# Forgetting attention with keys on partitions: maxima spread in one pass, row sums of seven heads inverted and spread through DRAM

## The chip, the cores and the metric

The kernel runs on one core of one Trainium2 chip. The metric is the device time of one execution in microseconds. The kernel before takes 2967.46 us (median of 3 runs, 2966.86 to 2971.1). TensorE (PE) multiplies, VectorE (DVE), ScalarE (ACT) and GpSimd (POOL) work elementwise, SyncE (SP) issues all the DMAs, in the order of its program, and waits on semaphores between them.

## The reference, cut to what matters

A step of a two-layer encoder: 1024 prompt frames and 32 new ones, width 1024. In each layer the mixer has two groups of heads, a sliding-window attention and a forgetting attention of 8 heads of 64; then comes an MLP. The change touches the forgetting attention over the prompt, and nothing else that takes time:

```python
F = jnp.cumsum(logf, axis=1)
s = jnp.einsum('bqhd,bkhd->bhqk', qi, k).astype(jnp.float32) * SCALE
s = s + Fi[..., None] - Fk[:, :, None, :]
s = jnp.where(kpos[None, :] <= qpos[:, None], s, -jnp.inf)
p = jax.nn.softmax(s, axis=-1)
return jnp.einsum('bhqk,bkhd->bqhd', p.astype(v.dtype), v)
```

Everything is fp32. The kernel splits each operand of the large products into a high part, rounded to the type fp32r (one pass of TensorE), and a low rest, and adds three products (high x high, high x low, low x high). Matmuls of plain fp32 operands are used for transposes and for small spreads.

## The kernel before

The program for each engine is written out by hand, layer by layer, with semaphores between the engines; every engine works its own list in order. `build` holds one block per engine.

The forgetting attention of a layer goes head by head (n = 0 to 7, and a short ninth round for what trails). A head has 12 steps p. Steps 0 to 7 are the key blocks of the second half of the queries (J = 1), steps 8 to 11 those of the first half (J = 0), as `c_piece` (line 356) says; a piece has 512, 384, 256 or 128 queries. Keys lie on partitions, queries along the free axis.

In each step TensorE does, in this order (loop at line 2097):

- `row_scores` (1973): a piece of the next head's scores with queries on partitions. VectorE takes its maximum (`fox_max`, 1519), and this is what frees one of two PSUM banks for the row scores two steps on. Head 7 has none of these, since there is no next head; head 0 does those of head 1 in pairs.
- `key_scores` (2036): the scores of this head's key block. ScalarE takes the exponential (`fox_exp`) and rounds it to the high part (`fox_hi`), VectorE or GpSimd makes the low part (`pt_lo_`, `pt_lo`; steps 1, 3, 5, 8, 10 are GpSimd's).
- `products` (2053): the three products with the values, four steps behind (LAG). The value tile holds 64 columns of ones beside the 64 value columns, so half of the 128 output rows are the row sums.

At fixed steps small things stand between these:

- `spread` (1995): the maxima lie on the query partitions, one column per block of 128. Four fp32 matmuls against the identity turn them into a row of 512, repeated over 64 output rows; ScalarE copies one of those rows into the stack `q2` (`max_row`, 1007), which the key scores of the same half wait for.
- `fox_raw` (1051) on ScalarE copies the finished output of a half, value rows and sum rows together, out of PSUM into a free part of `qf` or `kf` (`raw_out`, 384).
- `sum_columns` (2074): four fp32 matmuls with one moving column (128 x 1) bring the row of sums of a half onto partitions; VectorE inverts it there (`inverse`, 1577, on 128 x 4); `sum_spread` (2084) is four fp32 matmuls of 128 columns that turn it into a row again, repeated over 64 rows of PSUM; VectorE multiplies (`o_norm`, 1583). These follow one head late: at steps 1, 2 and 3 of the next head for J = 1, at 5, 7 and 8 for J = 0.
- `fox_o_hi` (ScalarE) and `o_lo` (GpSimd) split a finished pair of heads for the output projection.

SP's list for this stage (lines 505 to 537): before head n+2 can start, `load_set(n + 2)` copies the set of that head, two small rows from DRAM and two 256 KB copies within SBUF, after GpSimd's key copy; then `load_adas` brings two blocks of 1 MB of the adaLN weights, which TensorE multiplies in step 3 of the next head. The last of these is issued in head 4. When head 5's key scores are done, the caches of the new frames are loaded (lines 527 to 530, five DMAs, 1.1 MB), then the first block of `w_out`; the other three after head 7. ScalarE splits the first block at step 7 of head 7 (`split_hi`, 1086), VectorE at step 10. After the ninth round TensorE transposes the loaded caches (2129) and goes on with the output projection.

## Time and profile before

| | |
|---|---|
| median of 3 runs | 2967.46 us |
| profiled execution | 2964.09 us, span of the core 2962.3 us |
| granted TensorE clock, mean | 0.986 |
| PE busy | 2851.0 us, 96% |
| DVE, ACT, POOL busy | 1307.8, 981.0, 262.2 us |
| DMA queue, share of 16 engines | 21.1% |
| forgetting attention, heads 0 to 7 | about 397 to 593 us of the span in layer 0, and once more in layer 1 |

Busy times of matmuls are those of single pipelined records, so a group of short matmuls passes faster than the count times the mean; the distance from start to start in the timeline tells what it costs in the stream. A line number is that of the kernel before. "PEld" is the weight load that goes with a matmul. Offsets below are from a head's first matmul.

### The profile page before, as it was taken

What the parts mean: (1) busy time and instruction counts of PE and PEld (TensorE: products, weight loads), DVE (VectorE), ACT (ScalarE), POOL (GpSimd) and SP (SyncE); (2) the same over time, 40 slices, a digit from 0 to 9 for tenths busy, and PEclk for the clock granted to TensorE, in tenths of its full rate; (3) what the DMA queues carried; (4) which work ended last, traced back from release to release, by engine and by line L of the source; (5) the groups of instructions that cost most, each with busy time, mean ns of one, the idle gap of its engine ahead of it and who ended that gap; (6) DMA issues with size and microseconds to landing.
All of it is one profiled execution on the core that took longest, in us unless ns stands there. A gap on an engine that the chain in (4) does not pass through costs nothing. (4 is left out here: it accounts for less than half of the span.)

```text
span 2962.3 us, 47327 instructions
## 1 busy us (share of the span) xinstructions
PE 2851.0 (96%) x19353; PEld 2671.9 (90%) x19353; DVE 1307.8 (44%) x2431; ACT 981.0 (33%) x1978; POOL 262.2 (9%) x201
## 2 busy tenths in 40 slices
PE   6999899999999999999999997999999999999997
PEld 5999767798999999999989986777989999999997
DVE  3136765526433333333462477554173333333335
ACT  4215645625222112211242275455251122111222
POOL 0000134301000000000000002442010000000000
PEclk8999899999999999999999999999999999999999
DMA  8200143132211111111313003322221111111121
GB/s 300 72 33 31 37 137 108 40 125 78 87 58 43 57 57 57 53 60 57 114 68 101 26 9 101 108 80 75 88 88 58 43 42 56 44 42 42 42 82 64
DMA packets 142070, 211.78 MB, mean 71 GB/s; under 512 B 8928, under 2 KB 94992, under 8 KB 141392
## 3 DMA queue, kind: packets, MB, share of 16 engines
q1 hardware_dynamic: 141920, 209.66, 21.1%
q8 instruction: 108, 1.77, 0.2%
q14 instruction: 42, 0.34, 0.0%
HBM read 170.45 MB, written 31.00 MB: 68 GB/s over the span
## 5 line engine op out<-in xcount | busy, mean ns | idle before, releaser
L1747 PE MATMUL ps<-hh,wh 128*128 128x352 f32 x2112 | 691.1, 327 | 12.4 <-DVE wl L1263 11.0
L1749 PE MATMUL ps<-hh,wl 128*128 128x352 f32 x2112 | 680.1, 322 | 0.0
L1748 PE MATMUL ps<-hl,wh 128*128 128x352 f32 x2112 | 678.5, 321 | 0.0
L1747 PE MATMUL ps<-uh,wh 128*128 128x352 f32 x1536 | 500.2, 326 | 4.1 <-DVE modn L1699 2.6
L1748 PE MATMUL ps<-ul,wh 128*128 128x352 f32 x1536 | 493.0, 321 | 0.0
L1749 PE MATMUL ps<-uh,wl 128*128 128x352 f32 x1536 | 493.0, 321 | 0.0
L1747 PEld LDWEIGHTS ps<-hh,wh 128*128 128x128 f32 x2112 | 397.3, 188 | 18.4 <-DVE wl L1263 11.0
L1748 PEld LDWEIGHTS ps<-hl,wh 128*128 128x128 f32 x2112 | 398.4, 189 | 1.3
L1749 PEld LDWEIGHTS ps<-hh,wl 128*128 128x128 f32 x2112 | 397.4, 188 | 0.0
L739 ACT ACTIVATE wh<-raw 128x2048 fp32r<-128x2048 f32 (+1 forms) x86 | 164.4, 1911 | 579.0 <-PE ps L2191 579.0
L1712 DVE TENSOR_TENSOR y<-ps,y 128x352 f32<-128x352 f32 x336 | 172.9, 522 | 351.7 <-PE ps L1749 351.5
L1263 DVE TENSOR_TENSOR wl<-raw,wh 128x2048 fp32r<-128x2048 f32 (+1 forms) x86 | 198.1, 2303 | 226.2 <-ACT wh L739 226.2
L1747 PEld LDWEIGHTS ps<-uh,wh 128*128 128x128 f32 x1536 | 288.7, 188 | 6.6 <-DVE ul L1678 4.0
L1673 DVE TENSOR_TENSOR u_t<-r_t 128x352 f32<-128x352 f32 x192 | 100.8, 525 | 437.0 <-ACT r_t L1192 434.6
L1748 PEld LDWEIGHTS ps<-ul,wh 128*128 128x128 f32 x1536 | 289.0, 188 | 0.5
L1749 PEld LDWEIGHTS ps<-uh,wl 128*128 128x128 f32 x1536 | 288.1, 188 | 0.0
L1192 ACT ACTIVATE r_t<-ps 128x352 f32<-128x352 f32 x192 | 88.9, 464 | 510.4 <-PE ps L1749 510.4
L1747 PE MATMUL ps<-wh,hh 128*128 128x256 f32 (+1 forms) x720 | 208.4, 289 | 0.0
L1748 PE MATMUL ps<-wl,hh 128*128 128x256 f32 (+1 forms) x720 | 204.3, 284 | 0.0
L1749 PE MATMUL ps<-wh,hl 128*128 128x256 f32 (+1 forms) x720 | 203.3, 282 | 0.0
L723 POOL TENSOR_TENSOR sq<-sq 128x1408 f32<-128x1408 f32 x7 | 22.5, 3216 | 1682.8 <-ACT sq L802 1639.5
L1031 ACT ACTIVATE pt<-ps 128x512 f32<-128x512 f32 x192 | 94.0, 491 | 174.2 <-PE ps L2050 117.7
(285 smaller groups left out, 4374.2 us busy)
## 6 DMA issues: line engine op xcount, KB each, us to landing
ada_v<-w_ada SPq DMA_DIRECT2D x32, 1024.0 KB, 6.9
raw<-w_up SPq DMA_DIRECT2D x32, 1024.0 KB, 5.1
raw<-w_down SPq DMA_DIRECT2D x32, 1024.0 KB, 4.9
raw<-w_in SPq DMA_DIRECT2D x12, 1024.0 KB, 6.6
x_kept<-xr SPq DMA_DIRECT2D x6, 1408.0 KB, 9.6
xf<-x_kept SPq DMA_DIRECT2D x2, 4224.0 KB, 13.4
x_kept<-xf SPq DMA_DIRECT2D x6, 1408.0 KB, 5.8
xr<-x_kept SPq DMA_DIRECT2D x2, 4224.0 KB, 13.2
```

The costliest lines, as they stand in the source:

```text
L723: pool.tensor_tensor(sq[:, 0:4, 0:CH], sq[:, 0:4, 0:CH], sq[:, 4:8, 0:CH], ALU.add).then_inc(sm("sum_ok"), 1)
L739: return act.activation(out, in_, ACT.Copy, **kw)
L1031: act.activation(pt[g % RING][:, 0:N], ps[:, 2 + g % 2, 0:N], ACT.Exp).then_inc(sm("fs_exp"), 1)
L1192: act.activation(r_t[q % 2][:, :], ps[:, q % 4, 0:CH], ACT.Relu).then_inc(sm("u_relu"), 1)
L1263: dve.tensor_tensor(wl[slot(l, n)][:, 0:w], raw[slot(l, n)][:, 0:w], wh[slot(l, n)][:, 0:w].bitcast(F32), ALU.subtract).then_inc(sm("w_lo" ...
L1673: dve.tensor_tensor(u_t[q % 2][:, :], r_t[q % 2][:, :], r_t[q % 2][:, :], ALU.mult).then_inc(sm("u_sq"), 1)
L1712: dve.tensor_tensor(y[:, kt, cs], ps[:, DB[last][q], 0:CH], y[:, kt, cs], ALU.add).then_inc(sm("d_add"), 1)
L1747: pe.matmul(out, w_hi, m_hi, start=start and k == 0, stop=False)
L1748: pe.matmul(out, w_hi, m_lo, start=False, stop=False)
L1749: return pe.matmul(out, w_lo, m_hi, start=False, stop=stop and k == nk - 1)
```

## The change

Four things are changed.

1. `spread` reads `nmx` and the identity as fp32r, and writes 128 output rows instead of 64. For this VectorE writes a rounded identity `identr` at the start; the plain `ident` is now a view of it.
2. For heads 0 to 6 `sum_columns`, `inverse` on 128 x 4 and `sum_spread` go. Instead SP sends the row of sums to DRAM (`sums_out`, first DMA), reads it back as 32 x 16 (second DMA), VectorE inverts that, SP writes it to DRAM (`inverses_out`) and reads it back repeated over 64 rows (`inverses_in`) into a part of `kf` or `qf` that is free (`inv_out`), and `o_norm` multiplies two SBUF tiles. Head 7 keeps the way over TensorE.
3. The steps move. VectorE: `inverse` at steps 3 and 9 of the next head, `o_norm` at step 8 (J = 1) and at step 2 of the head after that (J = 0). `fox_o_hi` and `o_lo` of J = 0 move to the odd heads. `fox_raw` waits in each head from 1 on until the half two before it is normalised.
4. Semaphores are merged (`logf_ok` and `f_lo` into `lcum_ok` and `row_ok`) to make room for `fn_in` and `fb_in`.

The core of the diff:

```diff
-        ident = small("ident", [P, P], F32)
+        identr = small("ident", [P, P], F32R)
+        ident = identr[:, :].bitcast(F32)
...
-        nmx = small("nmx", [P, 2, 8], F32)
+        nmx = small("nmx", [P, 2, 8], F32R)
...
+        sd = nc.dram_tensor("s_rows", [2, 2, 512], F32, kind="Internal").ap()
...
+        def inv_out(n, J):
+
+            cs = slice(512 * J, 512 * J + 512)
+            return qf[:, n // 2, cs] if n % 2 else kf[:, max(n // 2, 1), cs]
...
+                def sums_out(n, J):
+
+                    h, i = n % 2, 2 * n + 1 - J
+                    r0 = 64 - 64 * h
+                    sp.wait_ge(sm("fu_ev"), l * 16 + i + 1)
+                    sp.dma_start(sd[0, i % 2:i % 2 + 1, :], raw_out(n, J)[r0:r0 + 1, :]).then_inc(sm("fn_in"), 16)
+                    sp.wait_ge(sm("fn_in"), (l * 14 + i) * 48 + 16)
+                    sp.dma_start(rs[:, i % 2, :], sd[0, i % 2, :].rearrange("(p f) -> p f", p=32)).then_inc(sm("fn_in"), 16)
+
+                def inverses_out(n, J):
+
+                    i = 2 * n + 1 - J
+                    sp.wait_ge(sm("fo_norm"), 2 * (l * 16 + i) + 1)
+                    sp.dma_start(sd[1, i % 2, :].rearrange("(p f) -> p f", p=32), ri[:, i % 2, :]).then_inc(sm("fn_in"), 16)
+
+                def inverses_in(n, J):
+
+                    h, i = n % 2, 2 * n + 1 - J
+                    if n == 0:
+                        sp.wait_ge(sm("fq_own"), l * 16 + 6)
+                        sp.wait_ge(sm("fk_lo"), l * 8 + 3)
+                    sp.wait_ge(sm("fn_in"), (l * 14 + i + 1) * 48)
+                    dst = inv_out(n, J)[64 * h:64 * h + 64, :]
+                    sp.dma_start(dst, sd[1, i % 2:i % 2 + 1, :].broadcast_to([64, 512])).then_inc(sm("fb_in"), 16)
+
                 sp.wait_ge(sm("fz_ok"), 7 * (l + 1))
-                for n in range(6):
-                    load_set(n + 2)
+                load_set(2)
+                sp.wait_ge(sm("ada_mm"), NB1 + l * NB2 + 3)
+                load_adas(3)
+                for n in range(1, NH_F):
+                    sums_out(n - 1, 1)
+                    if n < 6:
+                        load_set(n + 2)
+                    inverses_out(n - 1, 1)
                     if n < 5:
                         sp.wait_ge(sm("ada_mm"), NB1 + l * NB2 + n + 3)
                         load_adas(n + 3)
+                    inverses_in(n - 1, 1)
+                    if n == 7:
+                        wait_apart(sp, ("const_in", 80), ("fc_mm", l * FL + 7 * HP))
+                        load_w(l, W_WO0, a["w_out"][l1, :, 0:256].rearrange("l (k p) n -> p (l k) n", p=P))
+                    sums_out(n - 1, 0)
+                    inverses_out(n - 1, 0)
+                    inverses_in(n - 1, 0)
...
-                wait_apart(sp, ("const_in", 80), ("fc_mm", l * FL + 7 * HP))
-                for b in range(4):
-                    if b == 1:
-                        sp.wait_ge(sm("fc_mm"), (l + 1) * FL)
+                sp.wait_ge(sm("fc_mm"), (l + 1) * FL)
+                for b in range(1, 4):
...
+                        if n >= 3 and n % 2 == 1:
+                            pool.wait_ge(sm("fo_lo"), l * 7 + n - 2)
...
+                    if n >= 3 and n % 2 == 1:
+                        o_lo(n // 2 - 1, 0)
+                    pt_lo(n, 8)
+                    pt_lo(n, 10)
                     if n >= 2 and n % 2 == 0:
                         o_lo(n // 2 - 1, 1)
-                    pt_lo(n, 8)
-                    if n >= 2 and n % 2 == 0:
-                        o_lo(n // 2 - 1, 0)
-                    pt_lo(n, 10)
                 o_lo(3, 1)
...
-                    if n == 3:
-                        act.wait_ge(sm("fo_norm"), 2 * (l * 2 * NH_F + 4))
+                    if n >= 1:
+                        act.wait_ge(sm("fo_norm"), 2 * (l * 2 * NH_F + i - 1))
                     copy(raw_out(n, J), ps[:, 6 + i % 2, :]).then_inc(sm("fu_ev"), 1)
...
-                        if n >= 2 and n % 2 == 0 and p in (4, 9):
-                            fox_o_hi(n // 2 - 1, 1 - p // 9)
+                        if n >= 2 and n % 2 == 0 and p == 9:
+                            fox_o_hi(n // 2 - 1, 1)
+                        if n >= 3 and n % 2 == 1 and p == 3:
+                            fox_o_hi(n // 2 - 1, 0)
                         if n == 7 and p == 7:
                             split_hi(l, W_WO0)
+                fox_o_hi(3, 0)
...
-            dve.tensor_copy(cb[:, 0:P], ident[:, :])
+            dve.tensor_copy(cb[:, 0:P], iload[:, :])
+            dve.tensor_copy(identr[:, :], iload[:, :])
...
                 def inverse(n, J):
 
                     i = 2 * n + 1 - J
-                    dve.wait_ge(sm("fsc_mm"), 2 * (l * 2 * NH_F + i) + 1)
-                    dve.reciprocal(rinv[:, i % 2, :], ps[:, 4, 0:4]).then_inc(sm("fo_norm"), 1)
+                    if n == NH_F - 1:
+                        dve.wait_ge(sm("fsc_mm"), 4 * l + 2 * (1 - J) + 1)
+                        dve.reciprocal(rinv[:, i % 2, :], ps[:, 4, 0:4]).then_inc(sm("fo_norm"), 1)
+                    else:
+                        dve.wait_ge(sm("fn_in"), (l * 14 + i) * 48 + 32)
+                        dve.reciprocal(ri[:, i % 2, :], rs[:, i % 2, :]).then_inc(sm("fo_norm"), 1)
 
                 def o_norm(n, J):
 
                     j, t, h, r, other = parts(n)
                     i = 2 * n + 1 - J
-                    dve.wait_ge(sm("fsc_mm"), 2 * (l * 2 * NH_F + i) + 2)
-                    dve.tensor_tensor(qf[r, t, 512 * J:512 * J + 512], ps[r, 4, :], raw_out(n, J)[r, :], ALU.mult).then_inc(sm("fo_norm"), 1)
+                    if n == NH_F - 1:
+                        dve.wait_ge(sm("fsc_mm"), 4 * l + 2 * (1 - J) + 2)
+                        inv = ps[r, 4, :]
+                    else:
+                        dve.wait_ge(sm("fb_in"), (l * 14 + i + 1) * 16)
+                        inv = inv_out(n, J)[r, :]
+                    dve.tensor_tensor(qf[r, t, 512 * J:512 * J + 512], raw_out(n, J)[r, :], inv, ALU.mult).then_inc(sm("fo_norm"), 1)
...
+                        if n == NH_F and p == 0:
+                            o_norm(n - 2, 0)
+                        if n == NH_F and p in (1, 5):
                             inverse(n - 1, 1 - p // 5)
-                        if n and p in (3, 8):
+                        if n == NH_F and p in (3, 8):
                             o_norm(n - 1, 1 - p // 8)
+                        if 2 <= n < NH_F and p == 2:
+                            o_norm(n - 2, 0)
+                        if 1 <= n < NH_F and p in (3, 9):
+                            inverse(n - 1, 1 - p // 9)
+                        if 1 <= n < NH_F and p == 8:
+                            o_norm(n - 1, 1)
...
-                        ins = pe.matmul(ps[0:64, 5, x * P:(x + 1) * P], nmx[:, n % 2, 4 * J + x:4 * J + x + 1].broadcast_to([P, 64]), ident[:, :],
+                        ins = pe.matmul(ps[:, 5, x * P:(x + 1) * P], nmx[:, n % 2, 4 * J + x:4 * J + x + 1].broadcast_to([P, P]), identr[:, :],
...
-                        if n and p in (1, 5):
+                        if n == NH_F and p in (1, 5):
                             sum_columns(n - 1, 1 - p // 5)
-                        if n and p in (2, 7):
+                        if n == NH_F and p in (2, 7):
                             sum_spread(n - 1, 1 - p // 7)
```

What this does to the lists of three engines. First TensorE in steps 1 to 3 of head 1. `ps<-ident,nmx` is the maxima's spread, `k,q` and `k2,q2` scores of head 2 (L1989, L1990) and of head 1 (L2047, L2048), `pth`, `ptl`, `fvh` the products. Before:

```order
L2070 MATMUL ps<-pth_125,fvl 128x384
L2080 MATMUL ps<-ident,qf 128x1 [waits fo_norm,fu_ev]
L2080 MATMUL ps<-ident,qf 128x1 x3
L1989 MATMUL ps<-k_123,q_120 128x448 [waits fs_nm]
L1990 MATMUL ps<-k2c,q2c_117 128x448
L2047 MATMUL ps<-q_119,k_122 128x512 [waits fs_exp]
L2048 MATMUL ps<-q2b,k2b 128x512
L2070 MATMUL ps<-pth_126,fvh 128x256 [waits ft_lp]
L2070 MATMUL ps<-ptl_130,fvh 128x256
L2070 MATMUL ps<-pth_126,fvl 128x256
L2089 MATMUL ps<-ident,rinv 64x128 [waits fo_norm]
L2089 MATMUL ps<-ident,rinv 64x128 x3
```

Now, the same place:

```order
L2141 MATMUL ps<-pth_127,fvl 128x384
L2060 MATMUL ps<-k_125,q_122 128x448 [waits fs_nm]
L2061 MATMUL ps<-k2c,q2c_119 128x448
L2118 MATMUL ps<-q_121,k_124 128x512 [waits fs_exp]
L2119 MATMUL ps<-q2b,k2b 128x512
L2141 MATMUL ps<-pth_128,fvh 128x256 [waits ft_lp]
L2141 MATMUL ps<-ptl_132,fvh 128x256
L2141 MATMUL ps<-pth_128,fvl 128x256
L2060 MATMUL ps<-k_125,q_122 128x448 [waits fs_nm]
L2061 MATMUL ps<-k2c,q2c_119 128x448
```

The sum columns (L2080) and the inverse's spread (L2089) are gone; scores and products follow one another.

SyncE in head 1, from the set of head 3 on (`k2a`, `q2a`, `k`, `q` the set, `ada_v` the adaLN blocks). Before:

```order
L493 DMA k2a<-f_rows 2x1024 [waits fq_own]
L494 DMA q2a_116<-f_rows 2x1024
L495 DMA q2a_116<-q_118 64x1024
L496 DMA k_121<-k_121 64x1024
L502 DMA ada_v_184<-w_ada 128x4x512 [waits ada_mm]
L502 DMA ada_v_185<-w_ada 128x4x512
```

Now, with the sums of head 0 ahead of it:

```order
L531 DMA s_rows<-qf 1x512 [waits fu_ev]
L533 DMA rs<-s_rows 32x16 [waits fn_in]
L503 DMA k2a<-f_rows 2x1024 [waits fq_own]
L504 DMA q2a_118<-f_rows 2x1024
L505 DMA q2a_118<-q_120 64x1024
L506 DMA k_123<-k_123 64x1024
L539 DMA s_rows<-ri 32x16 [waits fo_norm]
L512 DMA ada_v_186<-w_ada 128x4x512 [waits ada_mm]
L512 DMA ada_v_187<-w_ada 128x4x512
L549 DMA kf<-s_rows 64x512 [waits fn_in,fk_lo,fq_own]
L531 DMA s_rows<-qf 1x512 [waits fu_ev]
L533 DMA rs<-s_rows 32x16 [waits fn_in]
```

The set stands behind the first two transfers of the sums, the inverses' way out behind the set, the adaLN blocks ahead of the inverses' way in, and the sums of the other half behind that.

VectorE in steps 8 to 11 of head 1 (`nmx` a maximum, `ptl` a low part, `qf<-` the normalisation). Before:

```order
L1524 TENSOR_REDUCE nmx<-ps 128x1 [waits fa_mm]
L1567 TENSOR_TENSOR ptl_131<-pt_102,pth_127 128x128 [waits ft_hi]
L1588 TENSOR_TENSOR qf<-ps,qf 64x512 [waits fsc_mm]
L1524 TENSOR_REDUCE nmx<-ps 128x1 [waits fa_mm] x2
L1567 TENSOR_TENSOR ptl_129<-pt_100,pth_125 128x384 [waits ft_hi]
L1524 TENSOR_REDUCE nmx<-ps 128x1 [waits fa_mm]
```

Now:

```order
L1577 TENSOR_REDUCE nmx<-ps 128x1 [waits fa_mm]
L1620 TENSOR_TENSOR ptl_133<-pt_104,pth_129 128x128 [waits ft_hi]
L1650 TENSOR_TENSOR qf<-qf,kf 64x512 [waits fb_in]
L1577 TENSOR_REDUCE nmx<-ps 128x1 [waits fa_mm]
L1638 RECIPROCAL ri<-rs 32x16 [waits fn_in]
L1577 TENSOR_REDUCE nmx<-ps 128x1 [waits fa_mm]
L1620 TENSOR_TENSOR ptl_131<-pt_102,pth_127 128x384 [waits ft_hi]
```

The normalisation of step 8 now waits for a DMA (`fb_in`), and the reciprocal, from step 5, stands at step 9 between two maxima and waits for one as well (`fn_in`).

## Rows read from the trace of the kernel before

**Rows 1.** The page, part 1: span; busy us, share, instructions of each engine.

```profile
span 2962.3 us, 47327 instructions
PE 2851.0 (96%) x19353; PEld 2671.9 (90%) x19353; DVE 1307.8 (44%) x2431; ACT 981.0 (33%) x1978; POOL 262.2 (9%) x201
```

**Rows 2.** Windows of heads 2 and 7: length, busy of each engine, PE clock, DMA.

```profile
445.80:471.90 26.10, 26.10 (x216) 20.71 (x216) 14.81 (x28) 14.59 (x33) 13.44 (x10) 1.00 0.33 102
574.00:593.00 19.00, 18.14 (x112) 14.46 (x111) 6.85 (x14) 15.17 (x33) 6.22 (x7) 1.00 0.19 58
```

**Rows 3.** Groups of instructions by line and shape, both layers: busy us, mean ns.

```profile
L2089 PE MATMUL ps<-ident,rinv 128*64 128x128 f32 x256 | 34.9, 279 | 1.8 <-DVE rinv L1581 1.8
L2003 PE MATMUL ps<-ident,nmx 128*64 128x128 f32 x256 | 34.8, 279 | 0.0
L2080 PE MATMUL ps<-ident,kf 128*128 128x1 f32 x128 | 15.4, 241 | 1.4 <-ACT kf L739 1.4
```

**Rows 4.** Timeline of TensorE, end of head 1 and head 2: start, duration us.

```profile
445.73 0.28 PE L2070 MATMUL ps<-pth,fvl 128*128 128x128 f32 x1
445.85 0.44 PE L1989 MATMUL ps<-k,q 128*128 128x512 f32 x1
...
460.11 0.39 PE L2070 MATMUL ps<-pth,fvl 128*128 128x512 f32 x1
460.34 0.95 PE L2080 MATMUL ps<-ident,kf 128*128 128x1 f32 x8
461.15 0.39 PE L1989 MATMUL ps<-k,q 128*128 128x320 f32 x1
...
464.00 0.40 PE L2070 MATMUL ps<-pth,fvl 128*128 128x512 f32 x1
464.32 1.09 PE L2089 MATMUL ps<-ident,rinv 128*64 128x128 f32 x8
465.34 0.50 PE L1989 MATMUL ps<-k,q 128*128 128x512 f32 x1
465.68 0.40 PE L1990 MATMUL ps<-k2a,q2a 68*128 68x512 f32 x1
...
468.34 1.09 PE L2003 MATMUL ps<-ident,nmx 128*64 128x128 f32 x8
469.35 0.44 PE L2070 MATMUL ps<-pth,fvh 128*128 128x384 f32 x1
```

**Rows 5.** DMA issues: count, KB each, median us from issue to landing.

```profile
s_fox_v<-vf SPq DMA_DIRECT2D x2, 64.0 KB, 7.3
...
s_fox_k<-ko SPq DMA_DIRECT2D x2, 64.0 KB, 1.6
cvs<-cache_swa_v SPq DMA_DIRECT2D x2, 64.0 KB, 4.2
...
ident<-consts SPq DMA_DIRECT2D x1, 64.0 KB, 1.9
```

**Rows 6.** Head 2's set load (timeline) and adaLN blocks (tile `ada_v`, 455 to 460).

```profile
455.95 0.26 SPq L493 DMA_DIRECT2D k2b<-f_rows  x1
L502 SPq DMA_DIRECT2D ada_v<-w_ada x2: 593/970/1346, 457.7 to 458.3; - x2
DMA to landing us min/median/max: 6.4/7.4/8.4
```

**Rows 7.** Timeline of VectorE in step 8 of head 2.

```profile
467.94 0.69 DVE L1588 TENSOR_TENSOR qf<-ps,kf 64x512 f32<-64x512 f32 x1
```

**Rows 8.** Timelines of SyncE and TensorE around head 7.

```profile
550.05 0.40 SPq L527 DMA_DIRECT2D ckf<-cache_fox_k  x1
573.86 22.17 SPq L415 DMA_DIRECT2D raw<-w_out  x3
...
600.53 1.09 PE L2129 MATMUL ps<-ident,ckf 128*128 128x128 f32 x8
```

More of the change, by code:

```diff
@@ L134, in build @@
         q2b = at("q2b", [P, SEQ], F32R, o)
+        rs = at("rs", [32, 2, 16], F32, dz + 2 * SLOTW * 4 + 8192)
+        ri = at("ri", [32, 2, 16], F32, dz + 2 * SLOTW * 4 + 8320)
         pt = [at(f"pt{i}", [P, 512], F32, sz + i * 2048) for i in range(RING)]
@@ L227, in build @@
         cload = at("cload", [P, 3 * P], F32, dz)
+        iload = at("iload", [P, P], F32, dz + 3 * P * 4)
         ps = nc.alloc_psum_tensor("ps", [P, 8, 512], F32)
         xd = nc.dram_tensor("x_kept", [P, KT, TOK], F32, kind="Internal").ap()
+        sd = nc.dram_tensor("s_rows", [2, 2, 512], F32, kind="Internal").ap()
         fd = nc.dram_tensor("f_rows", [NH_F, 2, SEQ], F32, kind="Internal").ap()
@@ L397, in _ @@
         def _(sp):
-            for n_, t in enumerate((ident, onesd, tri)):
+            for n_, t in enumerate((iload, onesd, tri)):
                 sp.dma_start(t[:, :], a["consts"][:, n_ * P:(n_ + 1) * P]).then_inc(sm("const_in"), 16)
@@ L464, in _ @@
                 sp.dma_start(a["s_fox_v"][l1, :, :].rearrange("l p n -> (l p) n"), vf[NEWP:P, TT, :]).then_inc(sm("out_v"), 16)
-                sp.wait_ge(sm("logf_ok"), l + 1)
+                sp.wait_ge(sm("lcum_ok"), 9 * l + 1)
                 sp.dma_start(a["p_fox_logf"][l1, :, :].rearrange("l (i p) n -> p (l i) n", p=P), logf[:, 0:TT, :]).then_inc(sm("side_out"), 16)
@@ L474, in _ @@
                     sp.dma_start(dst(n_ + "_swa_v"), vs[r0:P, i, :]).then_inc(sm("out_v"), 16)
-                sp.wait_ge(sm("f_lo"), 2 * (l + 1))
+                sp.wait_ge(sm("row_ok"), 5 * (l + 1))
                 sp.dma_start(fd, frow[:, :, :].bitcast(F32)).then_inc(sm("f_kept"), 16)
@@ L1333, in first_coefs @@
                 dve.tensor_scalar(lcs[:, 0, :], lc[:, 0, :], float(D), None, ALU.mult).then_inc(sm("row_ok"), 1)
-                dve.wait_ge(sm("row_ok"), 3 * l + 2)
+                dve.wait_ge(sm("row_ok"), 5 * l + 2)
                 dve.scalar_tensor_tensor(out=lcs[:, 1, :], in0=lc[:, 1, :], scalar=float(D), in1=lcs[:, 0, :], op0=ALU.mult, op1=ALU.add).then_inc(sm("row_ok"), 1)
@@ L1434, in _ @@
                         dve.scalar_tensor_tensor(out=logf[:, :, :].rearrange("p i h -> p (i h)"), in0=fg[:, :, :].rearrange("p i h -> p (i h)"),
-                                                 scalar=0.0, in1=fga[:, :, :].rearrange("p i h -> p (i h)"), op0=ALU.min, op1=ALU.subtract).then_inc(sm("logf_ok"), 1)
+                                                 scalar=0.0, in1=fga[:, :, :].rearrange("p i h -> p (i h)"), op0=ALU.min, op1=ALU.subtract).then_inc(sm("lcum_ok"), 1)
                         dve.memset(lcum[:, 0, :], 0.0).then_inc(sm("lcum_ok"), 1)
-                        dve.wait_ge(sm("logf_ok"), l + 1)
+                        dve.wait_ge(sm("lcum_ok"), 9 * l + 1)
                     if u == U_KV + 1 and 1 <= i < TT:
-                        dve.wait_ge(sm("lcum_ok"), l * TT + i)
+                        dve.wait_ge(sm("lcum_ok"), l * 9 + 1 + i)
                         dve.scalar_tensor_tensor(out=lcum[:, i, :], in0=logf[:, i - 1, :], scalar=float(D), in1=lcum[:, i - 1, :],
@@ L1527, in fox_max @@
                         dve.tensor_tensor(nmx[:, n % 2, 4:8], nmp[:, n % 2, :, 0], nmp[:, n % 2, :, 1], ALU.min).then_inc(sm("fs_nm"), 1)
-                dve.wait_ge(sm("row_ok"), 3 * l + 1)
+                dve.wait_ge(sm("row_ok"), 5 * l + 1)
                 row_max(0)
@@ L1751, in _ @@
             pe.wait_ge(sm("const_in"), 80)
+            pe.wait_ge(sm("cb_ok"), 1)
             pe.transpose(ps[:, 7, 0:16], crow[:, :], ident[0:16, 0:16]).then_inc(sm("c_tr"), 1)
@@ L1830, in ko_transposes @@
                     else:
-                        pe.wait_ge(sm("f_lo"), 2 * l + i + 1)
+                        pe.wait_ge(sm("row_ok"), 5 * l + i + 4)
                     t0 = i * P if i < TT else TAIL
@@ L1837, in cumulate @@
                 def cumulate():
-                    pe.wait_ge(sm("logf_ok"), l + 1)
-                    pe.wait_ge(sm("lcum_ok"), (l + 1) * TT)
+                    pe.wait_ge(sm("lcum_ok"), 9 * l + 1)
+                    pe.wait_ge(sm("lcum_ok"), (l + 1) * 9)
                     for i in range(TT):
@@ L2019, in _ @@
                         scores(2)
-                        pe.wait_ge(sm("f_lo"), 2 * (l + 1))
+                        pe.wait_ge(sm("row_ok"), 5 * (l + 1))
                         pe.wait_ge(sm("ko_ev"), (l + 1) * (TT + 1))
@@ L2117, in _ @@
                             products(n - 1, HP + p - LAG)
-                        if n and p in (1, 5):
+                        if n == NH_F and p in (1, 5):
                             sum_columns(n - 1, 1 - p // 5)
-                        if n and p in (2, 7):
+                        if n == NH_F and p in (2, 7):
                             sum_spread(n - 1, 1 - p // 7)
                 pe.wait_ge(sm("cache_in"), (l + 1) * 80)
-                pe.wait_ge(sm("row_ok"), 3 * (l + 1))
+                pe.wait_ge(sm("row_ok"), 5 * l + 3)
                 pe.wait_ge(sm("fs_exp"), (l + 1) * FL)
```

3 lines of the change are left out of this document (2 added, 1 removed).

## The prediction

> **What bounds the kernel now.** I read the page's busy times first [rows 1]: TensorE is busy 2851.0 of 2962.3 us, and no other engine reaches half, so work taken from TensorE shortens the run wherever nothing else arrives late. Then the windows over the forgetting attention [rows 2]: in head 2 TensorE is busy in all of its 26.10 us, VectorE in 14.81, ScalarE in 14.59. In head 7, which has no row scores of a next head beside it, TensorE is busy 18.14 of 19.00 us, but ScalarE 15.17: that head has little to give. The list of lines [rows 3] shows what is touched. Each fp32 matmul leaves two records: the inverse's spreads (4 matmuls per head and query half, 16 halves, 2 layers, so 128 matmuls) are 256 records, the maxima's as many, and the sum columns 256 too, 128 of them on kf. The timeline of TensorE in head 2 [rows 4] gives what each costs in the stream, which is not the 279 or 241 ns of one pipelined record.
>
> **What is removed.** A block of sum columns starts at 460.34 and the next matmul at 461.15: 0.81 us, and that next one is about 0.08 late to its successor, so 0.89. A block of inverse spreads starts at 464.32 and ends at 465.34 (1.02); 0.32 instead of the usual 0.23 us passes ahead of it (464.00 to 464.32, against 460.11 to 460.34), and the 512-column matmul behind it takes 0.34 instead of 0.23 (465.34 to 465.68): 1.21. A pair costs 2.10 us. Fourteen pairs a layer go (heads 0 to 6). Twelve of them stand in heads 1 to 6, where TensorE has no gap: 12 x 2.10 = 25.2 us a layer. The two that stood in head 7 are taken up below.
>
> **The maxima's spread.** It starts at 468.34 and the next matmul at 469.35, 1.01, with some 0.2 around it like the inverse's. The changed one is four one-pass matmuls of 128 columns, all 128 output rows. The nearest row is a 128-column matmul of that type, 0.12 us from start to start (445.73 to 445.85, [rows 4]): 4 x 0.12 + 0.09 for the change of type = 0.55, against 1.21 to 1.25: 0.7 saved. Bounds: no gain at all, if the pace stays that of the fp32 records, and 1.0, if four cost as little as one does now. I take 0.7. Of 16 a layer, 15 stand in heads 0 to 6: 10.5 us. The Trainium skill (FP8 and Floating Point Precision, TensorE Precision Notes) gives true fp32 four passes through the array; by that the new block would be a quarter of 1.01, 0.25, and 30 spreads would give some 6 us more. The 0.12 row speaks against it: a short matmul does not shrink in proportion, as its weight load stays.
>
> With 5.6 us less (two pairs, two spreads) a head would last 20.5 instead of 26.1 us (head 6, with no adaLN matmuls, still less). VectorE and ScalarE, with 14.8 and 14.6 us in it, still fit, so only waits can take the gain back.
>
> **What is added: a chain through SP.** Per query half: the row of sums to DRAM (A1), from DRAM as 32 x 16 (A2), the reciprocal on VectorE, the inverses to DRAM (C), and back spread over 64 rows (E). SP issues in order and waits for each, so the halves follow each other and the set and adaLN loads stand between them. Four more for the second half: F1, F2, G, H. No row shows such a transfer. Nearest: a 64 KB store 1.6 us from issue to landing, a 64 KB load 1.9 on idle queues, 4.2 for cvs behind 1.1 MB, and 7.3 for s_fox_v, 64 KB right behind a 2 MB store [rows 5]. So a hop costs 1.4 to 7.3. I take 1.6 out and 1.9 in where the queue is empty, and the end of the load ahead where it is not, for s_fox_v shows that a small transfer does not overtake. The Trainium skill (DMA: Bandwidth & Descriptors, Anatomy of one DMA) puts the fixed part at about 2.0 us, most of it the receipt of the write, heaviest at HBM; that would add 0.4 to each outward hop, below 1 us a head here. The 1.6 disagrees with it a little and goes in.
>
> Head 2 as it would be, from its start (now 445.85). The raw copy lands at about 2.2; A1 3.9, A2 5.9; VectorE comes to the reciprocal at about 8: hidden. The set load waits for GpSimd's key copy. It is issued now at 455.95 [rows 6], 10.1 after the head's start; one sum block and one spread ahead of it shrink, so 8.5. C is issued behind its four DMAs, at 10.2, and lands at about 14, since the set copies are in the queue. The adaLN blocks follow C; now the second lands at 458.3 + 8.4 = 466.7, 10.8 after the set load's issue [rows 6], so at 19.4. E is issued at 14.2 behind them and lands at 19.8. VectorE reaches the normalisation that needs it (now 467.94 [rows 7], 22.1 after the start, less 4.9 removed ahead of it) at 17.2, and waits **2.6 us**. Behind it in VectorE's queue stand the maxima of steps 9 to 11, which free the banks of the next row scores. F1 is held by the same loads, F2 lands at about 22, so the second reciprocal holds VectorE again, until 22.3. TensorE needs the maximum of step 9 at 19.6 and gets it at 21.2 (1.6 late); that of step 10 at 22.1, and gets it at 22.8 (0.7 late). So 2.3 us of wait in each head with an adaLN load behind its set, heads 1 to 4: 9.2 us a layer. In heads 5 and 6 no adaLN load is issued: E lands at about 16, before 17.2, at no cost. H lands 3 us into the next head and its reader comes at step 2, 6 us in: hidden. ScalarE's and GpSimd's moved copies (0.63 and 1.3 us each) are the same number as before; the extra waits of the raw copies are for the half two back, and cost nothing while VectorE is no later than above.
>
> **Head 7 and what follows.** TensorE is rid of 2 x 2.10 + 0.7 = 4.9 us, but ScalarE's 15.2 us plus one output copy moved in (0.6) leave at most 3. And the SP chain takes that: the first w_out block, issued at 573.86 as head 7 starts [rows 8], now waits for A1 to E of head 6, some 9 us, and lands at 14; ScalarE wants it at step 7, about 11.3 in, and stands 2.5 us. The cache loads, issued at 550.05, a head earlier than needed, now come after the last H. F1 stands behind the w_out block and lands at 13.5, F2 at 15.5; VectorE comes to the second reciprocal at about 17.3, ScalarE being late; G lands at 19.2, H is issued, then the five cache loads from 19.9 to 22.8, the last landing 4.2 us on, at 27. TensorE starts on them 26.2 after the head's start now (600.53). So head 7 with its end gives nothing and loses 0.8. Bounds: +3 and -5 a layer. What hides this chain today is head 7's own PE-made inverse, ending at the same 26 us.
>
> The start (two more casts on VectorE before TensorE's first transpose) is 0.5 us at most and lies before the x rows land: 0. The merged semaphores: 0.
>
> **Sum.** A layer: 25.2 + 10.5 - 9.2 - 0.8 = 25.7 us; both, taken alike: 51. The profiled execution took 2964.09, so 2913; the median of the runs shown is 3.4 above it: **2916 us**.
>
> **The rivals.**
> - *All hops hide.* If the E and F transfers get between the adaLN packets, VectorE does not wait: 35.7 a layer, and with 1 gained in head 7 73 us: 2894. For it: the queues are a third busy over the head, and 16 engines serve them. Against: 7.3 for s_fox_v. The Trainium skill (DMA: Bandwidth & Descriptors, Queues, rings and completion order) says that descriptors of one ring are consumed in order on each engine; with it the loads delay E, and that row agrees.
> - *Hops of 3 us.* Then the SP loop itself (A1, A2, set, C, F1 behind the loads, F2, G) lasts about 25.5 us a head, and heads 1 to 4 save 0.6 each, 5 and 6 2.5, the tail loses 5: some 5 a layer, 2957. At 2.5 us it is about half way, 2937.
> - *Slower: the SP loop becomes the period of a head.* With hops of 4.2 us (cvs) A takes 8.4, the set load comes after it, F1 ends at 22.5, F2 26.7, G 31, and the next A1 can only then be issued: 29.7 us a head against 26.1, 3.6 x 4; the tail loses 10; less 2 saved in heads 0 and 6: 22 a layer, 3011. It decides from about 3.3 us a hop. For it: small transfers next to large ones do take 4.2. Against: the queues are empty for two thirds of a head, and the idle rows say 1.6 and 1.9.
> - *The spread in one pass is no cheaper.* Then 10.5 a layer go: 2937, still faster.
>
> **Chances.** Partly stalled as summed 0.5 (its own range 2903 to 2932); all hidden 0.2; hops of 2.5 to 3.2 us 0.15; spread not cheaper 0.05; slower loop 0.1. Within 0.2% (6 us) of 2967 is no change for this kernel: only a sliver between the last ones, 0.03. Slower by more: 0.09. Faster: 0.88. Range 2888 to 2948.
>
> **What would show it.** Right: head 2 lasts about 22 to 23 us, head 5 about 20.5; in heads 1 to 4 VectorE's product of raw row and inverse waits for a DMA, and TensorE's row scores of steps 11 and 0 wait for a maximum; the new spread takes about 0.5 us; head 7 stays near 18. Wrong: heads 1 to 4 as long as head 5 (the delay behind the loads overrated); heads beyond 24 us with SP never idle (hops underrated); TensorE's granted clock falling in the new gaps, of which the sum holds nothing.

## The result, and the profile after

The changed kernel takes 2944.18 us (median of five runs) against 2967.46: a ratio of 0.9916, 95% interval 0.9897 to 0.9934. That is 23 us less, where 51 were forecast. The profiled execution of the changed kernel took 2945.54 us. Its page, the span, the busy times (against [rows 1]) and the granted clock in 40 slices:

```profile
span 2943.7 us, 46289 instructions
PE 2805.3 (95%) x18777; PEld 2635.4 (90%) x18777; DVE 1320.8 (45%) x2432; ACT 980.6 (33%) x1978; POOL 264.3 (9%) x201
PEclk8999999899999999999999998998999999999999
```

Mean clock 0.975 against 0.986. Windows from VectorE's split of the values (`fvl`, step 6) to the next head's: heads 1, 2 and 3 of layer 0, and a head of layer 1 (columns as in [rows 2]; the ninth is the clock):

```profile
434.51:458.99 24.48, 22.49 (x177) 17.87 (x176) 15.43 (x27) 13.66 (x30) 10.70 (x9) 0.93 0.40 120
458.99:485.06 26.07, 24.03 (x177) 19.08 (x176) 15.82 (x27) 14.70 (x32) 11.96 (x10) 0.87 0.36 113
485.06:509.33 24.27, 22.44 (x177) 17.68 (x176) 16.00 (x28) 13.67 (x30) 12.20 (x10) 0.93 0.40 121
1906.26:1929.09 22.83, 20.90 (x177) 16.65 (x176) 16.08 (x27) 14.69 (x32) 11.96 (x10) 1.00 0.42 129
```

The kernel before had 26.10 us at 1.00 and no idle time there [rows 2]. Now a head lasts 24.3 to 26.1 where the clock stood below 1.00, and 22.83, the forecast's 22.8, in the one head where it did not. SyncE's timeline in head 2, against [rows 6]:

```profile
446.42 0.22 SPq L531 DMA_DIRECT2D s_rows<-kf  x1
447.54 0.30 SPq L533 DMA_DIRECT2D rs<-s_rows  x1
454.83 0.59 SPq L539 DMA_DIRECT2D s_rows<-ri  x1
455.47 1.83 SPq L512 DMA_DIRECT2D ada_v<-w_ada  x2
458.05 0.47 SPq L549 DMA_DIRECT2D qf<-s_rows  x1
458.56 0.45 SPq L531 DMA_DIRECT2D s_rows<-kf  x1
464.66 0.33 SPq L533 DMA_DIRECT2D rs<-s_rows  x1
```

The sums' hop out to DRAM takes 1.1 us on empty queues (446.42 to 447.54), 6.1 behind the adaLN blocks (458.56 to 464.66); each time the next issue waits for it. What follows on VectorE (against [rows 7]) and TensorE (against [rows 4]), in brackets the idle time ahead and who ended it:

```profile
465.29 0.69 DVE L1650 TENSOR_TENSOR qf<-kf,qf 64x512 f32<-64x512 f32 x1 [2.16 <-DMA qf<-s_rows]
```

```profile
451.22 1.95 PE L1858 MATMUL ps<-ada_v,scp 128*32 128x128 f32 x64 [0.45 <-ACT q2c L787]
...
462.72 0.64 PE L2074 MATMUL ps<-ident,nmx 128*128 128x128 f32 x4
463.20 0.39 PE L2141 MATMUL ps<-pth,fvh 128*128 128x384 f32 x1
...
466.62 0.37 PE L2060 MATMUL ps<-k,q 128*128 128x128 f32 x1 [1.59 <-DVE nmx L1577]
...
468.88 0.63 PE L2061 MATMUL ps<-k2b,q2b 68*128 68x512 f32 x1
469.31 0.63 PE L2118 MATMUL ps<-q,k 128*128 128x512 f32 x1
469.74 0.63 PE L2119 MATMUL ps<-q2a,k2a 128*128 128x512 f32 x1
```

The spread takes 0.48 us from start to start (462.72 to 463.20). TensorE waits 1.59 at step 11, and behind that wait matmuls of 512 columns follow each other at 0.43 us instead of 0.23: half rate, 1.2 GHz. This is the head with clock 0.87.

Head 7 and what follows: ScalarE, TensorE and windows of the stretch (against [rows 8]).

```profile
573.22 1.91 ACT L787 ACTIVATE wh<-raw 128x2048 fp32r<-128x2048 f32 x1 [3.96 <-DMA raw<-w_out]
```

```profile
575.67 0.39 PE L2118 MATMUL ps<-q,k 128*128 128x256 f32 x1 [3.81 <-ACT pt L1079]
582.17 1.84 PE L2151 MATMUL ps<-ident,kf 128*128 128x1 f32 x8 [1.38 <-DVE qf L1650]
592.31 1.97 PE L2200 MATMUL ps<-ident,ckf 128*128 128x128 f32 x8
596.43 0.43 PE L1817 MATMUL ps<-hh,wh 128*128 128x352 f32 x1
```

```profile
572.00:576.00 4.00, 0.33 (x2) 0.30 (x2) 0.15 (x1) 2.78 (x4) 0.00 (x0) 1.00 0.14 48
576.00:580.00 4.00, 3.98 (x17) 3.52 (x16) 3.46 (x5) 2.77 (x8) 2.09 (x2) 0.50 0.07 25
584.00:590.00 6.00, 5.31 (x23) 4.57 (x22) 0.88 (x2) 1.11 (x2) 1.18 (x1) 0.50 1.03 356
590.00:596.00 6.00, 5.73 (x25) 4.27 (x25) 1.96 (x4) 2.43 (x2) 1.46 (x5) 0.50 0.02 6
```

ScalarE stood 3.96 us for the w_out block, TensorE 3.81 us for ScalarE, and from there to the output projection (596.43) the clock is at half: the cache transposes take 1.97 instead of 1.09.

### The profile page after: what moved, and what is told of

It reads as the page before. It is cut to its first block and busy times, and to the rows that moved or that the text cites. A ratio compares the mean times of both kernels' runs of the same rounds, so it can differ in the third digit from the quotient of the medians.

```text
span 2943.7 us, 46289 instructions
## 1 busy us (share of the span) xinstructions
PE 2805.3 (95%) x18777; PEld 2635.4 (90%) x18777; DVE 1320.8 (45%) x2432; ACT 980.6 (33%) x1978; POOL 264.3 (9%) x201
## 5 line engine op out<-in xcount | busy, mean ns | idle before, releaser
L787 ACT ACTIVATE wh<-raw 128x2048 fp32r<-128x2048 f32 (+1 forms) x86 | 164.4, 1912 | 587.4 <-PE ps L2262 579.1
L1817 PEld LDWEIGHTS ps<-wh,hh 128*128 128x128 f32 x720 | 137.4, 191 | 0.4 <-issue 0.4
```

What stands on the lines that cost most here:

```text
L787: return act.activation(out, in_, ACT.Copy, **kw)
L1817: pe.matmul(out, w_hi, m_hi, start=start and k == 0, stop=False)
```

## The experiments

Every trace gives three lengths: the mean of heads 1 to 4 of both layers (step 6 to step 6); from step 6 of head 0 to step 6 of head 6; and from there to the first matmul of the output projection, which I call the tail (the last two for layers 0 / 1).

| kernel | median us | ratio to before, interval | heads 1-4 | step 6, head 0 to 6 | tail |
|---|---|---|---|---|---|
| before | 2967.46 | 1 | 26.1 | 156.5 / 157.3 | 37.2 / 38.8 |
| changed | 2944.18 | 0.9916 (0.9897-0.9934) | 24.4 | 141.7 / 138.7 | 44.2 / 44.3 |
| e1 filler | 2937.20 | 0.9899 (0.9883-0.9915) | 22.9 | 134.7 / 133.5 | 44.3 / 43.5 |
| e2 adaLN late | 2914.85 | 0.9829 (0.9815-0.9843) | 21.1 | 127.0 / 126.8 | 42.9 / 42.8 |
| e3 w_out early | 2937.03 | 0.9891 (0.9876-0.9906) | 24.4 | 142.1 / 138.5 | 38.5 / 40.3 |
| e4 spread only | 2948.28 | 0.9930 (0.9917-0.9944) | 24.6 | 147.5 / 147.6 | 38.6 / 38.7 |
| e5 both moves | 2906.49 | 0.9800 (0.9784-0.9815) | 21.2 | 127.5 / 126.9 | 38.1 / 39.6 |
| e6 + freed sum columns | 2901.54 | 0.9775 (0.9760-0.9789) | 21.2 | 127.2 / 126.8 | 36.0 / 35.2 |
| e7 chain only | 2946.78 | 0.9931 (0.9917-0.9945) | 23.7 | 140.3 / 140.0 | 45.8 / 46.2 |
| e8 gap by VectorE | 2933.14 | 0.9886 (0.9869-0.9902) | 23.0 | 134.8 / 134.7 | 44.3 / 45.1 |
| e9 tail filler | 2947.76 | 0.9931 (0.9918-0.9943) | 24.3 | 137.8 / 141.8 | 42.7 / 43.7 |
| e10 = e6 + tail filler | 2906.22 | 0.9788 (0.9776-0.9801) | 21.2 | 127.4 / 126.9 | 32.2 / 32.2 |
| e11 = e6 + early caches | 2902.23 | 0.9780 (0.9766-0.9794) | 21.2 | 127.6 / 126.9 | 32.2 / 35.9 |
| e12 = e10 + early caches | 2897.80 | 0.9766 (0.9753-0.9780) | 21.2 | 127.7 / 127.0 | 32.2 / 32.2 |

Each ratio is to runs of the kernel before taken beside that experiment, whose medians lie between 2965.3 and 2969.9; most medians are of five runs, e3 and e8 of four, e9 of six. What lies outside the two stretches moves a few us from run to run (the changed kernel's own five runs span 2934.67 to 2947.9). So two medians less than some 8 us apart are hardly told apart by their intervals, and the lengths, each from one trace, are the sharper reading.

### e1: work in the gap of heads 1 to 4

```diff
+                            if 1 <= n <= 4 and p == 11:
+                                for x in range(6):
+                                    pe.matmul(ps[:, 4, :], zerob[:, :], cb[:, :], start=True, stop=True, ...)
                             for a_ in a_at(n, p):
                                 row_scores(n + 1, a_)
```

> The changed kernel with six bf16 matmuls of 512 columns, whose product nobody reads, ahead of the row scores of step 11 in heads 1 to 4: where TensorE stands 1.4 to 1.9 us for a maximum. They take away no wait. Theory (the granted clock): in the changed kernel each of these waits is followed by a stretch at 1.2 GHz, 27 us of such stretches in the two layers, in which half the time is lost; work in the gap keeps the clock at 2.4 GHz, so some 13 us less: 2931, and the windows of heads 1 to 4 read 1.00. Rival (the waits are the whole loss, the clock falls for another reason or costs nothing): 2944, windows as before, or slightly slower where the fillers reach over the end of the wait.

Two of the four windows of layer 0, and what is left of the wait in the second:

```profile
436.67:459.39 22.72, 22.23 (x183) 17.16 (x182) 15.42 (x27) 13.66 (x30) 10.71 (x9) 1.00 0.42 128
459.39:482.84 23.45, 22.20 (x183) 17.11 (x182) 16.10 (x28) 14.70 (x32) 11.99 (x10) 1.00 0.41 126
```

```profile
467.55 0.33 PE L2060 MATMUL ps<-k,q 128*128 128x128 f32 x1 [0.81 <-DVE nmx L1577]
```

All eight heads read 1.00. A head is 1.5 us shorter although TensorE does 1.3 us more work, and the two stretches of head 0 to 6 together 12.2 us shorter, as the theory had it (13). The median fell by only 7, about half way between theory and rival, with an interval that overlaps the changed kernel's: this kernel's profiled run has 2 to 3 us more before step 6 of head 0 and again after the second tail than the changed kernel's. A gap of 0.81 us alone did not pull the clock down.

### e2: the adaLN loads behind F1 and F2

```diff
                     inverses_out(n - 1, 1)
-                    if n < 5:
-                        sp.wait_ge(sm("ada_mm"), NB1 + l * NB2 + n + 3)
-                        load_adas(n + 3)
                     inverses_in(n - 1, 1)
...
                     sums_out(n - 1, 0)
+                    if n < 5:
+                        sp.wait_ge(sm("ada_mm"), NB1 + l * NB2 + n + 3)
+                        load_adas(n + 3)
```

> The changed kernel with one move in SP's order: the adaLN loads of head n+3 are issued behind the second half's two sum transfers instead of ahead of the first half's inverses. Theory (the loads ahead of E and F delay VectorE, TensorE waits 1.5 us in each of heads 1 to 4, and the clock falls behind each wait): both go, 12 us of waits and 13 us of clock, so about 2919; heads 1 to 4 then last about as long as head 5 plus the adaLN matmuls, 22 us. Rival (the clock has nothing to do with the waits): 2932. Second rival (the four small transfers are slow by themselves, not through the loads): 2944.

The window of head 1 (head 2 is the same, 21.09 us at 1.00), and the same normalisation on VectorE as above, now without a wait:

```profile
434.49:455.60 21.11, 20.66 (x177) 16.55 (x176) 16.04 (x28) 13.65 (x30) 11.57 (x9) 1.00 0.45 140
...
459.77 0.69 DVE L1650 TENSOR_TENSOR qf<-kf,qf 64x512 f32<-64x512 f32 x1
```

29 us less than the changed kernel, more than the change itself had brought. Waits and low clock of heads 1 to 4 are both gone: 3.3 us in each of eight heads is 26.5. With e1 and the 22.83 us head this splits into 1.7 for the wait and 1.5 to 1.6 for the clock behind it.

### e3: the first w_out block behind A1 and A2 of head 6

```diff
                     sums_out(n - 1, 1)
+                    if n == 7:
+                        wait_apart(sp, ("const_in", 80), ("fc_mm", l * FL + 7 * HP))
+                        load_w(l, W_WO0, a["w_out"][l1, :, 0:256].rearrange("l (k p) n -> p (l k) n", p=P))
...
                     inverses_in(n - 1, 1)
-                    if n == 7:
-                        wait_apart(sp, ("const_in", 80), ("fc_mm", l * FL + 7 * HP))
-                        load_w(l, W_WO0, ...)
```

> The changed kernel with the first w_out block issued right behind the first half's two sum transfers of head 6, instead of behind its inverses. Theory: ScalarE then does not stand 4.0 us for the raw block at step 7 of head 7, TensorE does not stand 3.8 us behind it, and its clock does not fall to 1.2 GHz for the rest of head 7 and the sums: 4 us and up to 9 us a layer, so 2944 less 16 to 26, about 2923. Rival (the tail is held by the late cache loads, or the clock falls anyway at the waits for the last normalisations): 2936 to 2944, with the clock at 0.5 there still.

```profile
574.48 1.93 ACT L787 ACTIVATE wh<-raw 128x2048 fp32r<-128x2048 f32 x1
...
579.68 2.83 DVE L1316 TENSOR_TENSOR wl<-raw,wh 128x2048 fp32r<-128x2048 f32 x1
...
583.55 1.06 PE L2151 MATMUL ps<-ident,kf 128*128 128x1 f32 x8 [2.62 <-DVE qf L1650]
```

ScalarE no longer waits, and the tail is 5.7 and 4.0 us shorter. The median of 2937 lies 7 below the changed kernel's, in the rival's range (2936 to 2944) and far from the theory's 2923, and the rival's reason is what the trace shows: the next wait took over. The sum columns stand 2.62 us for head 6's last normalisation, and the clock still falls behind that. The inverses of this normalisation come over DRAM and land at 582.70; but VectorE has no idle time ahead of it either, since its own split of the w_out block (2.83 us), which the change put in front of the normalisation, keeps it until 582.5. Which of the two holds it is not separated by any run.

### e4: the maxima's spread alone, in the kernel before

The edit is the change's `identr`, `nmx` and `spread` and nothing else.

> The kernel before with the maxima's spread alone changed: four one-pass matmuls to 128 rows instead of four fp32 ones; the sums stay as they were. Theory (the term of the forecast: 0.7 us a spread, 30 of them on the path): 21 us less than before, 2946; head 2 lasts 26.1 less 1.4, 24.7 us. Rival (the miss lies here, the spread is worth half or nothing): 2957 to 2967. If it gives 0.85 us each, as the block's 0.40 us in the changed kernel would have it: 2942.

```profile
437.08:461.69 24.61, 24.61 (x208) 19.93 (x207) 14.38 (x28) 14.08 (x31) 10.68 (x9) 1.00 0.34 108
```

26.1 to 24.6 is 1.47 us for two spreads, 0.73 each, against 0.7 forecast. The kernel gains 19.5.

### e7: the chain alone, spread as before

```diff
-                        ins = pe.matmul(ps[:, 5, ...], nmx[...].broadcast_to([P, P]), identr[:, :],
+                        ins = pe.matmul(ps[0:64, 5, ...], nmx[...].bitcast(F32).broadcast_to([P, 64]), ident[:, :],
```

> The changed kernel with the maxima's spread as before (four fp32 matmuls to 64 rows): the chain of sums through DRAM alone. Theory (the loss lies in the chain, what follows its waits included): the spread was worth 19.5 us when it was changed by itself, so 2944 + 19 = 2963, within 4 us of the kernel before, against a forecast of 30 us for this part. Rival (the two parts disturb each other, a shorter head being what lets the chain stall): 2950 or less, since with a head 1.4 us longer the chain's waits shrink by as much.

```profile
436.38:459.89 23.51, 22.40 (x185) 17.46 (x184) 15.67 (x27) 13.65 (x30) 10.73 (x9) 1.00 0.42 125
459.89:483.50 23.61, 22.37 (x185) 17.42 (x184) 16.24 (x28) 14.69 (x32) 11.99 (x10) 1.00 0.41 126
```

```profile
467.40 0.33 PE L2060 MATMUL ps<-k,q 128*128 128x128 f32 x1 [0.77 <-DVE nmx L1577]
```

The rival is right, and my theory for this run fell. Beside the chain, the spread that is worth 19.5 us alone brings 2.6 between the medians, and nothing clear of the intervals, which overlap. With the dearer spread the same wait is 0.65 to 0.79 us in six heads and 1.27 and 1.35 in two, the clock stays at 1.00 in heads 1 to 4, and they last 23.7 us; with the cheaper spread TensorE comes earlier to a maximum that is held by a DMA, waits 1.35 to 1.89, and the clock falls: 24.4. Less work made these heads longer.

### e8: the same gap without a DMA

The kernel of e2 with this on VectorE, results unused:

```diff
+                    for x in range(4 if a == 9 and 2 <= n <= 5 else 0):
+                        dve.tensor_reduce(jnk[...], ps[:, a % 2, 0:w], AX.X, ALU.max, negate=True)
```

> The kernel with the adaLN loads late, in which TensorE has no gap in heads 1 to 4, with four more reductions on VectorE (results unused) ahead of the maximum of step 9 in these heads, so that TensorE waits some 1.6 us there again, with no DMA in it. Theory (a gap of this size pulls the granted clock to 1.2 GHz for a while, whatever causes it): 8 waits of 1.6 us and some 13 us of low clock come back: 2915 + 26 = 2941, windows of heads 1 to 4 at 0.91 to 0.93. Rival (the clock fell in the changed kernel for another cause, such as the transfers): 2928, windows at 1.00.

```profile
479.23:502.07 22.84, 20.85 (x177) 16.61 (x176) 17.55 (x32) 13.66 (x30) 12.21 (x10) 1.00 0.43 129
502.07:526.30 24.23, 22.45 (x177) 17.65 (x176) 17.97 (x31) 14.72 (x32) 11.95 (x10) 0.93 0.39 122
```

```profile
486.77 0.33 PE L2063 MATMUL ps<-k,q 128*128 128x128 f32 x1 [1.52 <-DVE nmx L1580]
...
509.44 0.33 PE L2063 MATMUL ps<-k,q 128*128 128x128 f32 x1 [1.32 <-DVE nmx L1580]
```

2933, between the two. A gap with no transfer in it does pull the clock down, in two of eight heads (the same one in both layers), and costs 1.4 us more there (24.23 against 22.84). But the 1.52 us gap did not and the 1.32 us gap did, while in the changed kernel seven of eight gaps of 1.35 to 1.89 did. So the length of one gap doesn't settle it; what does stays open. (In e7 a gap of 1.35 us did not either, and in e9 one of 2.00 did not.) In heads 1 to 4 of all fourteen traces, none below 1.3 us was followed by a fall.

### e9: work in the 3.8 us gap of head 7

Fifteen unread matmuls ahead of the key scores of step 10, as in e1.

> The changed kernel with fifteen bf16 matmuls of 512 columns, products unread, ahead of the key scores of step 10 in head 7, where TensorE stands 3.8 us for ScalarE; no wait is taken away. Theory (clock): about 3.2 of the 3.8 us are filled, the clock stays at 2.4 GHz there, and the 20 us at half rate that follow in each layer shrink to what the later waits (1.4 and 0.7 us) cause: 5 to 9 us a layer, some 2930. From VectorE's value split of step 6 in head 6 to the output projection: 36 to 39 us instead of 44.2. Rival (the stretch is bound by VectorE's, ScalarE's and GpSimd's chain of the last sums, so that a slower TensorE costs little there): 42 us or more, 2940 to 2944.

```profile
573.60 0.38 PE L2118 MATMUL ps<-q,k 128*128 128x256 f32 x1 [0.82 <-ACT pt L1079]
...
580.11 1.12 PE L2151 MATMUL ps<-ident,kf 128*128 128x1 f32 x8 [2.49 <-DVE qf L1650]
```

The rival is right. In layer 0 the clock held until 580, then fell behind the wait for head 6's normalisation, which had grown from 1.38 to 2.49; the tail is only 1.5 and 0.6 us shorter, the median not at all. In the changed kernel's tail it is the chain of waits that costs; most of the low clock there fills time that would have been waited away.

The heads of this run hold a second answer to e8. In head 2 of layer 0 TensorE waits 2.00 us at step 11, and the clock stays:

```profile
460.89:484.21 23.32, 20.87 (x177) 16.60 (x176) 16.09 (x27) 14.72 (x32) 11.96 (x10) 1.00 0.41 128
...
468.92 0.33 PE L2060 MATMUL ps<-k,q 128*128 128x128 f32 x1 [2.00 <-DVE nmx L1577]
```

### e5, e6: both moves, and the freed sum columns

e5 is e2 and e3 together. In e6 the sum columns of head 7 no longer wait for head 6's last `o_norm`; VectorE does `inverse(7, 1)` first:

```diff
-                        if n == NH_F and p == 0:
-                            o_norm(n - 2, 0)
                         if n == NH_F and p in (1, 5):
                             inverse(n - 1, 1 - p // 5)
+                        if n == NH_F and p == 1:
+                            o_norm(n - 2, 0)
```

> The two moves in SP's order together: adaLN loads behind the second half's sum transfers, and the first w_out block right behind the first half's sum transfers of head 6. Theory: they act in different stretches (heads 1 to 4; head 7 and the sums behind it), so the gains add: from the first sum transfer of head 0 to the output projection 123.6 + 30 us a layer against 138.4 + 35.5 in the changed kernel; 2915 less some 9: 2906. Rival (the tail's clock depends on what came before, or the w_out load delays the head's small transfers): 2912 to 2915.

> As the kernel with both moves, and in head 7 the sum columns no longer wait for head 6's last normalisation: VectorE takes head 7's first reciprocal ahead of it. With the w_out block early, that wait of 2.6 us is the longest left in the tail, and the granted clock falls to half behind it. Theory: the wait and the low clock behind it (10 to 14 us at half, so 5 to 7 us) both go: 2906 less 2 x 6, about 2894. Rival (other waits of this stretch, GpSimd's ptl and ScalarE's last raw copy, hold the end or the clock): 2900 to 2906.

e5 adds up: 2906.5, that is 37.7 below the changed kernel, where e2 and e3 give 29.3 + 7.2. e6 gives 5 more, not 12, as its rival had it; tail 36.0 / 35.2. Its first sum column does not wait any more, but short waits of 0.5 to 1.0 us and a low clock stay.

### e10 to e12: what is left in the tail

e10 fills those short waits (four, two and three unread matmuls), e11 issues the cache loads ahead of `inverses_out(5, 0)`, e12 does both.

> The kernel with both moves and the freed sum columns, with such matmuls in the last gaps of head 7 too: four ahead of its product of step 8 (1.0 us free), two ahead of the first spread (0.5), three ahead of the second sum columns (0.7). Theory: a layer has 3 to 10 us of low clock left in this stretch; if short gaps in a row cause it, they go, 2 to 5 us a layer: 2893 to 2898. Rival (gaps below 1 us do not pull the clock down, the low stretch comes from the fp32 blocks of few columns themselves, which the fillers leave): 2901 or a little more.

> The kernel with both moves and the freed sum columns, and the five cache loads issued a head earlier again (before head 5's second inverses go out), as in the kernel before; the last three w_out blocks then follow head 7's start of the sums directly. Theory (with ScalarE and TensorE earlier, the w_out blocks behind the cache loads are next late): 0 to 4 us a layer, 2894 to 2901. Rival (in this kernel the blocks land in time, the cache loads are only moved): 2901.

> The same with the matmuls in the last gaps of head 7. Without the early cache loads these brought the output projection forward by 3.4 us a layer but ended at 2906: ScalarE then stood 3.1 us for the second w_out block, TensorE 4.1 us for ScalarE, and the granted clock fell behind it. Theory: with the cache loads out of the way the block lands some 3 us earlier, that wait goes and the clock stays: 2890 to 2896. Rival (the block is late by its own issue, which waits for head 7's last normalised inverses): 2903 or more, as before.

e10, ScalarE and TensorE behind the tail:

```profile
571.83 1.92 ACT L787 ACTIVATE wh<-raw 128x2048 fp32r<-128x2048 f32 x1 [3.08 <-DMA raw<-w_out]
...
577.79 0.76 PE L2237 MATMUL ps<-kst,aqs 128*64 128x160 f32 x8 [4.12 <-ACT aqs L787]
```

e12, the same place:

```profile
576.28 0.76 PE L2236 MATMUL ps<-kst,aqs 128*64 128x160 f32 x8 [0.93 <-ACT aqs L786]
```

In e10 the tail is 3.4 us a layer shorter, with no low clock left in it, and the run is no shorter (2906 against e6's 2902, ratios 0.9788 and 0.9775 with overlapping intervals): ScalarE and then TensorE (4.12 us in layer 0, 1.62 in layer 1) stand for the second w_out block, which is queued behind the cache loads. That wait and the low clock behind it are some 7 us of the 13 by which the stretch from the tail of layer 0 to head 0 of layer 1 is longer than in e6; the rest stays open. Early cache loads alone leave the median where it was (e11, as its rival had it); with the fillers they bring 8 (e12), and the wait is down to 0.93: 2897.8, the lowest median of this study, 46 below the changed one and 69 below the one before. It lies between theory (2890 to 2896) and rival (2903). e6, without any idle work, is within 4 of it, and their intervals overlap.

The two tails of e11 show the clock by itself. Until the clock falls the same waits stand at the same places (0.96 and 0.98 us for GpSimd's low part, both 22 us into the window), with no fillers in either:

```profile
537.20:569.40 32.20, 28.80 (x180) 22.50 (x178) 18.54 (x34) 21.86 (x47) 13.87 (x15) 1.00 0.48 151
1956.59:1992.50 35.91, 32.66 (x180) 25.95 (x178) 18.61 (x34) 22.64 (x47) 13.88 (x15) 0.86 0.42 136
```

Layer 0 kept the full clock and took what e10 takes with its fillers, layer 1 did not and took 3.7 us more. So what the fillers of e10 take away is the low clock, and it can also stay away without them.

## Why the prediction failed

- **The pairs and the spread: right.** Forecast 5.6 us a head; in e2, where no wait on the chain is left, a head is 26.1 - 21.1 = 5.0 shorter, and 0.45 of the rest is a wait that the forecast lacked: the adaLN matmuls now come before ScalarE has copied the row of maxima (`[0.45 <-ACT q2c L787]`). The spread alone: 0.73 against 0.7. The head without adaLN work: 18.5 against 18.4.
- **The mechanism of the stall: right, its size a little high.** E and F1 stood behind the adaLN blocks; VectorE waited 2.16 (forecast 2.6), TensorE 1.5 on the mean at step 11 (1.6), and the further 0.7 at step 0 never came. Cost 1.7 a head against 2.3. That the one head at full clock took the forecast's 22.8 is partly luck: it gained 0.6 less than forecast and waited 0.6 less. The hops out to DRAM took 1.1 to 1.4 on empty queues where 1.6 was taken, the read back over 64 rows 2.7 to 3.1 where 1.9 was. The Trainium skill (DMA: Bandwidth & Descriptors, Anatomy of one DMA) gives a fixed part of about 2.0 us, fitted on transfers that GpSimd issues. SyncE's 2 KB out to DRAM with its receipt took 1.1 here, so for these transfers the measurement decides.
- **The step that failed first: no term for the granted clock.** The text named "TensorE's granted clock falling in the new gaps, of which the sum holds nothing", and left it at that. It fell in seven of eight heads, for 1.5 us each in six of them and 3.2 in one: 12 us. From step 6 of head 0 to that of head 6 the forecast comes to 133.7 us a layer, measured are 140.2 on the mean, so 13 us of what is missing lie here: clock 12, ScalarE's 0.45 in ten heads 4.5, the stall 4.8 cheaper. (Missing are 28 us between the medians, 32 between forecast and profiled execution, 2913 and 2945.5; what the two stretches don't hold lies outside them.)
- **The second: "Head 7 and what follows", -0.8 a layer.** The times of the transfers were right: the w_out block was issued 9.1 us into the head (568.05) and landed at 14, and the last cache load landed at 26 (forecast 27). But the step compared only the ends of the transfers with where TensorE starts the cache transposes. ScalarE's stand (2.5 forecast, 3.96 measured) was to be absorbed by the 3 us that TensorE had saved. It was not: the exponentials, the last products, the sum columns, `inverse`, the spreads and two normalisations form one chain behind it, and the sum columns in it stand for head 6's last normalisation, which both H and VectorE's split of the w_out block hold until 581.2. The transposes start 33.3 us into the head, not 26. The tail was to be 36.9 us and took 44.3: 7.4 a layer, 15 us in all. e3 takes 4.9 a layer of it away, and e6 takes 3.3 more than e5, with the low clock behind these waits.
- **The rivals.** "All hops hide" (2894) is what a mere reordering comes close to (2902, 2898). Slower loops and slow hops did not occur; on empty queues a hop out took 1.1 to 1.4 us.

## What to carry to other kernels

Where a change shortens the bounding engine's work and adds a wait, price the wait by what the clock does behind it: here a wait of 1.5 us cost 3.3. A gain on that engine can be lost nearly whole once the head's pace is set by the wait, as e7 shows (2.6 us left of 19.5); test the parts apart and together. Small transfers belong ahead of the large loads of the same queue, and a stall near the end of a stage must be followed through every engine to the stage's last instruction.
